# Tap transforms and gate sums inside products, the last token tile's output ahead of its state, the first output weights split three steps sooner

## What was changed

The four tap transforms move from behind the first q, k, v unit into it, ahead of its k-tiles 2, 4, 6 and 7. The gate sums move from behind the thirteenth unit into it, one token tile's pair ahead of each of the k-tiles 2 to 6 and the last sum ahead of k-tile 7; only that last one still waits for GpSimd's `gx`. In the scan of the last token tile VectorE evacuates the output (`with_gate`) before it updates the state, not after. In `ORDER` the first `w` step stands ahead of the last `a` step and of the first two `s` steps of the last tile, on all engines.

```diff
--- before.py
+++ after.py
@@ -194,7 +194,7 @@
 ORDER = (
     "pqpqpqttttapqpqpqpbqpgpagbppaabbpazgbpabaabpgbababbaafbaqfbabababaaabafqqabbfbbababfafbbfbaqabzb"
     "fabbqqabbzqaazbtzbbabcfabpazbaafbaabbsasabaabaabsbtsaappaasbbaasbasabbapppbabaabpbabbacbstbabaab"
-    "aabaabbsatazsaabaazbaabaabscaabtabasbaabsababaasbsstaassaaacansasasasswsshhhwssshww"
+    "aabaabbsatazsaabaazbaabaabscaabtabasbaabsababaasbsstaassaaacansasaswasssshhhwssshww"
 )
 
 
@@ -739,14 +739,14 @@
                     pe.wait_ge(x_ready, k + 1)
                     pass_over(k, w_hi, x_lo, 2, lambda u: None)
 
-            def product(u, slot, kt, xh, xl, k_sem=None, k_base=0, lo=0, out=None, halfway=None):
+            def product(u, slot, kt, xh, xl, k_sem=None, k_base=0, lo=0, out=None, between_k={}):
 
                 w_half = half_of(lo)
 
                 pe.wait_ge(w_lo_ready, u + 1)
                 for k in range(kt):
-                    if halfway is not None and k == KT - 1:
-                        halfway()
+                    if k in between_k:
+                        between_k[k]()
                     if k_sem is not None:
                         pe.wait_ge(k_sem, k_base + k + 1)
                     for n, (w, x) in enumerate(((w_hi, xh), (w_hi, xl), (w_lo, xh))):
@@ -755,7 +755,7 @@
                             last = nc.tensor.matmul(ps[:, slot if out is None else out, half, 0:w_half], w[:, slot, k, :],
                                                     x[:, k, a:a + w_half],
                                                     start=(k == 0 and n == 0), stop=(k == kt - 1 and n == 2),
-                                                    skip_group_check=halfway is not None)
+                                                    skip_group_check=bool(between_k))
                 last.then_inc(unit_done, 1)
 
             def mean_square(stage, u, lo=0):
@@ -884,7 +884,7 @@
                 u0 = parts[0].u
                 if stage == 0:
                     first_pair()
-                    product(u0 + 2, 2, KT, x_hi, x_lo, halfway=first_mean)
+                    product(u0 + 2, 2, KT, x_hi, x_lo, between_k={KT - 1: first_mean})
                     product(u0 + 3, 3, KT, x_hi, x_lo)
                 for j in range(4 if stage else 0):
                     u = u0 + j
@@ -952,14 +952,16 @@
 
             ident = m("ident")
 
-            def tap_transforms():
-
-                pe.wait_ge(dft_in, 16)
-                pe.wait_ge(psum_free, U_QKV)
-                for q, (kind, part) in enumerate((k, a) for k in "ps" for a in "ab"):
-                    n = BLOCKS[0 if kind == "p" else -2][2]
-                    last = mm(bank(4 + q)[0:n, :], d(f"tap_{part}_{kind}", CW), d("conv_w", CW))
-                last.then_inc(taps_ps, 1)
+            def tap_transform(q):
+
+                kind, part = "ps"[q // 2], "ab"[q % 2]
+                n = BLOCKS[0 if kind == "p" else -2][2]
+                if q == 0:
+                    pe.wait_ge(dft_in, 16)
+                    pe.wait_ge(psum_free, U_QKV)
+                ins = mm(bank(4 + q)[0:n, :], d(f"tap_{part}_{kind}", CW), d("conv_w", CW))
+                if q == 3:
+                    ins.then_inc(taps_ps, 1)
 
             def window_in(b):
 
@@ -997,8 +999,6 @@
 
             def between(i):
 
-                if i == 0:
-                    tap_transforms()
                 if 1 <= i < 1 + NBLK:
                     window_in(i - 1)
                 if 2 <= i < 2 + NBLK:
@@ -1006,15 +1006,18 @@
                 if 3 <= i < 3 + NBLK:
                     window_out(i - 3)
 
-            def gate_sums():
-
-                pe.wait_ge(s["gx_ready"], 1)
-                for t, (c0, n) in enumerate(TILES):
-                    g = gate["g"][0:n, t, :]
-                    mm(bank(7)[:, H * t:H * (t + 1)], tile_mask("incl", t, cols=P), g)
-                    mm(bank(7)[:, H * (NT + t):H * (NT + t + 1)], ones[:] if t else mask[0:n, MASK["same4"]], g)
-                mm(bank(7)[:, 2 * NT * H:2 * NT * H + H * NG], ones[0:n0, :],
-                   gx[0:n0].rearrange("p h g -> p (h g)")).then_inc(s["gsum_ps"], 1)
+            def gate_sum(t):
+
+                if t == NT:
+                    pe.wait_ge(s["gx_ready"], 1)
+                    mm(bank(7)[:, 2 * NT * H:2 * NT * H + H * NG], ones[0:n0, :],
+                       gx[0:n0].rearrange("p h g -> p (h g)")).then_inc(s["gsum_ps"], 1)
+                    return
+                pe.wait_ge(gates_ready, 1)
+                n = TILES[t][1]
+                g = gate["g"][0:n, t, :]
+                mm(bank(7)[:, H * t:H * (t + 1)], tile_mask("incl", t, cols=P), g)
+                mm(bank(7)[:, H * (NT + t):H * (NT + t + 1)], ones[:] if t else mask[0:n, MASK["same4"]], g)
 
             def norm_sums(t, b0, b1):
 
@@ -1038,10 +1041,14 @@
             for i in range(NQ + H):
                 u = U_QKV + i
                 pe.wait_ge(psum_free, u - 3 if i < 2 else u - 1)
-                product(u, u % 4, KT, x_hi, x_lo, out=u % 2)
+                inside = {}
+                if i == 0:
+                    inside = {k: lambda q=q: tap_transform(q) for q, k in enumerate((2, 4, 6, 7))}
+                if i == NQ:
+                    inside = {t + 2: lambda t=t: gate_sum(t) for t in range(NT + 1)}
+                product(u, u % 4, KT, x_hi, x_lo, out=u % 2, between_k=inside)
                 between(i)
                 if i == NQ:
-                    gate_sums()
                     norm_sums(0, 4, 5)
                 if i == NQ + 1:
                     norm_sums(1, 4, 5)
@@ -2449,6 +2456,14 @@
                 dve.wait_ge(s["o_factor"], t + 1)
                 V.tensor_tensor(qo[:, :, cols], qo[:, :, cols], h4(work[:, 3, :], n), ALU.mult).then_inc(s["o_ready"], 1)
 
+            def new_state_of(t):
+                dve.wait_ge(s["s_ps"], t + 1)
+                dve.wait_ge(s["s_ready"], t)
+                for hd in range(H):
+                    last = V.scalar_tensor_tensor(S[:, hd, 0, :], S[:, hd, 0, :], f_all[:, t, hd:hd + 1],
+                                                  heads(6, P)[:, hd, :], ALU.mult, ALU.add)
+                last.then_inc(s["s_ready"], 1)
+
             def scan(t, i):
                 c0, n = TILES[t]
                 cols = slice(c0, c0 + n)
@@ -2462,15 +2477,13 @@
                         dve.wait_ge(s["att4_ps"], 1)
                     V.tensor_tensor(VN[:], U_[p][:], heads(6, P), ALU.add).then_inc(s["vn_ready"], 1)
                 if i == 3:
-                    dve.wait_ge(s["s_ps"], t + 1)
-                    dve.wait_ge(s["s_ready"], t)
-                    for hd in range(H):
-                        last = V.scalar_tensor_tensor(S[:, hd, 0, :], S[:, hd, 0, :], f_all[:, t, hd:hd + 1],
-                                                      heads(6, P)[:, hd, :], ALU.mult, ALU.add)
-                    last.then_inc(s["s_ready"], 1)
+                    if t < 4:
+                        new_state_of(t)
                     dve.wait_ge(z_ready, H)
                     dve.wait_ge(s["osq_ready"], t + 1)
                     with_gate(t, heads(7, n), cols).then_inc(s["o_evac"], 1)
+                    if t == 4:
+                        new_state_of(t)
                 if i == 6:
                     dve.wait_ge(s["o_evac"], t + 1)
                     normed(t, cols, n)
```

## The computation

```python
p = rmsnorm(h) @ w_in          # q|k|v (12 x 128) | z (4 x 128) | beta | alpha | conv value, conv gate
qkv = silu(causal_dwconv([s_qkv, qkv_pre], qkv_conv_w))             # width 4
g = -exp(a_log) * softplus(a_raw + dt_bias)                          # gates, one a head and token
# gated delta rule, over tiles of tokens; gc is the running sum of g in a tile
v_new = u_c - w_c @ s
o = (q * exp(gc)) @ s + att @ v_new
s = s * exp(g_last) + (k * exp(g_last - gc)).T @ v_new
o = rmsnorm(o, o_norm) * silu(z)
c = silu(rmsnorm(causal_dwconv([s_conv, val * sigmoid(gate)], conv_w) + conv_b))   # width 31
h = h + concat(o, c) @ w_out
```

## Where the time went without the edit

| | us |
|---|---|
| median of three runs | 1208.45 |
| lowest, highest | 1207.03, 1209.76 |
| the profiled execution, its own time | 1213.22 |
| its span in the trace | 1211.1 |
| PE busy | 1194.6 (99%) |
| PEld busy | 1167.1 (96%) |
| DVE busy | 787.3 (65%) |
| ACT busy | 515.8 (43%) |

### Its profile

One profiled execution on the slowest core, in us unless ns is written; L12 is line 12 of the kernel. 1 busy time (PEld: TensorE's weight loads), 2 busy tenths in 40 slices (PEclk: granted clock), 3 DMA queues, 4 the chain that ended last, 5 costly groups with the idle time before them and its releaser, 6 DMA issues.

```text
span 1211.1 us, 21067 instructions
## 1 busy us (share of the span) xinstructions
PE 1194.6 (99%) x8832; PEld 1167.1 (96%) x8832; DVE 787.3 (65%) x1155; ACT 515.8 (43%) x820; POOL 75.2 (6%) x58
## 2 busy tenths in 40 slices
PE   9999999999999999999999998999999999999997
PEld 9999999999999998999989897999999999999997
DVE  6897565767566644666447786537785667675764
ACT  6345343535344542333443444433444344353355
POOL 0000000000000300000125210220000000000003
PEclk9999999999999999999999999999999999999999
DMA  5322212222223422111600002322123131222112
GB/s 189 127 86 73 105 61 96 88 105 79 96 79 109 127 73 79 60 53 54 125 4 1 1 2 88 117 84 88 53 105 109 72 116 62 96 104 105 70 71 78
DMA packets 39212, 99.68 MB, mean 82 GB/s; under 512 B 12112, under 2 KB 15568, under 8 KB 39120
## 3 DMA queue, kind: packets, MB, share of 16 engines
q1 hardware_dynamic: 38064, 96.00, 23.5%
q10 hardware_dynamic: 1056, 2.36, 0.5%
HBM read 92.91 MB, written 5.44 MB: 81 GB/s over the span
## 4 chain that ended last, share of the span: by engine, by line
PE 96%; DVE 2%; ACT 1%; issue 1%; DMA 0%; POOLq 0%; DVEq 0%; POOL 0%; SPq 0%
PE ps L839 34%; PE ps L806 21%; PE ps L755 20%; PE ps L951 12%; PE ps L1329 4%; PE ps L719 1%; PE ps L1135 1%; PE ps L1343 1%; PE ps L1241 1%; ACT x_hi L1411 1%; DVE w_lo L1906 1%; DVE h L1968 1%; PE ps L921 0%; PE ps L973 0%; DMA h<-x_t 0%
## 5 line engine op out<-in xcount | busy, mean ns | idle before, releaser
L839 PE MATMUL ps<-x_hi,s_hi 128*128 128x296 f32 (+1 forms) x576 | 171.2, 297 | 0.2
L839 PE MATMUL ps<-x_hi,s_lo 128*128 128x296 f32 (+1 forms) x576 | 170.9, 297 | 0.0
L839 PE MATMUL ps<-x_lo,s_hi 128*128 128x296 f32 (+1 forms) x576 | 170.9, 297 | 0.0
L755 PE MATMUL ps<-x_hi,w_hi 128*128 128x296 f32 (+1 forms) x608 | 136.8, 306 | 0.3 <-DVE x_lo L1911 0.3
L755 PE MATMUL ps<-x_lo,w_hi 128*128 128x296 f32 (+1 forms) x608 | 133.0, 300 | 0.0
L755 PE MATMUL ps<-x_hi,w_lo 128*128 128x296 f32 (+1 forms) x608 | 132.5, 299 | 0.0
L839 PE MATMUL ps<-t_hi,s_hi 128*128 128x296 f32 (+1 forms) x432 | 128.3, 297 | 0.0
L839 PE MATMUL ps<-t_hi,s_lo 128*128 128x296 f32 (+1 forms) x432 | 128.1, 297 | 0.0
L839 PE MATMUL ps<-t_lo,s_hi 128*128 128x296 f32 (+1 forms) x432 | 128.0, 296 | 0.0
L2005 DVE TENSOR_TENSOR s_lo<-s_sum,s_hi 128x1024 fp32r<-128x1024 f32 x72 | 88.2, 1225 | 44.2 <-ACT s_hi L1398 41.5
L839 PEld LDWEIGHTS ps<-x_hi,s_hi 128*128 128x128 f32 x576 | 108.4, 188 | 0.6 <-issue 0.6
(11 more groups left out here) (316 smaller groups left out, 2558.8 us busy)
## 6 DMA issues: line engine op xcount, KB each, us to landing
raw<-weights SPq DMA_DIRECT2D x150, 512.0 KB, 3.4
raw<-weights SPq DMA_DIRECT2D x16, 384.0 KB, 3.5
S<-states SPq DMA_DIRECT2D x1, 2048.0 KB, 11.8
new_state<-S ACTq DMA_DIRECT2D x1, 2048.0 KB, 6.9
y_t<-h SPq DMA_DIRECT2D x4, 336.0 KB, 2.3
h<-x_t SPq DMA_DIRECT2D x4, 296.0 KB, 4.7
h<-x_t SPq DMA_DIRECT2D x2, 592.0 KB, 7.5
raw<-weights SPq DMA_DIRECT2D x4, 256.0 KB, 5.2
```

The lines of the kernel that those rows point to most:

```text
L755: last = nc.tensor.matmul(ps[:, slot if out is None else out, half, 0:w_half], w[:, slot, k, :], x[:, k, a:a + w_half], start=(k == 0 and ...
L839: last = nc.tensor.matmul(out, w[:, k, :], x[:, k, :], start=(start and k == 0 and r == 0), stop=(k == KT // 2 - 1 and r == 2), skip_group ...
```

## Expected

The prediction took TensorE to bound the mixer, busy nearly throughout. Its terms, 3.4 + 1.7 - 0.5 + 1.8 + 1.4 + 0.7 = 8.5 us off 1208.45, gave 1200.0 us, range 1196.5 to 1204.5.

## On the chip

New time over old: 0.997, so close to no change.

| | before | after |
|---|---|---|
| executions timed together | 16 | 16 |
| median, us | 1209.15 | 1205.42 |
| lowest, highest, us | 1206.81, 1210.46 | 1203.75, 1207.13 |
| the profiled execution, its own time | 1213.22 | 1204.99 |
| its span in the trace | 1211.1 | 1203.2 |

The ratio is 0.997, with a 95% interval of 0.9962 to 0.9978: faster by 3.7 us. The forecast was 1200.0 us, with 1196.5 as the lower and 1204.5 as the upper bound, so the direction was right and the size was not. The two traces, however, differ by 7.9 us, twice what the timed executions do.

The account below looks back on a forecast made before the run.

Parts of the forecast that it names:

- The dealing gives back 3.4 and 1.7 us of low clock.: Behind the tap transforms and the gate sums: small matmuls dealt among k-tiles keep the clock up, saving 3.4 and 1.7 us.
- The dealing costs 0.5 us.: On TensorE: the small matmuls remain, and more changes between them and full products may cost 0.5 us.
- The two waits of TensorE at the end of the scan give 1.8 us (for `w_lo`) and 1.4 us (for `qo`), and the clock behind them 0.7.: Scan's end: earlier split saves 1.8 us, output before state 1.4; of up to 1.7 us low clock, 0.7 is counted.
- The new wait on VectorE that the forecast allowed 1.0 us for: Ahead of the normalisation: VectorE's state updates, head splits and second weight split in a row may make PE wait; 0.7 of 1.7 counted.
- The second FFN just starts earlier.: Behind the mixer: the second FFN only begins sooner, with no gain or loss of its own in the sum.
- the forecast's 8.5 us: Whole kernel: the total predicted saving, 3.4 + 1.7 - 0.5 + 1.8 + 1.4 + 0.7 us, taken off 1208.45 us.

## Review

### Why the change gave 3.7 us and not 8.5

The main cause of the measured gain is the end of the scan. With the output of the last token tile ahead of its state and the first output weights split sooner, and nothing else, the kernel ran at 0.9975 of the time before (0.9965 to 0.9986), 3.0 us; the whole change ran at 0.997 (0.9962 to 0.9978), 3.7 us. Both dealings together without it ran at 0.9999 (0.9986 to 1.0012). That the forecast had the direction right it owes to this third part.

**The dealing gives back 3.4 and 1.7 us of low clock.** This is the step of the forecast that failed. The forecast read from one trace of the kernel before that TensorE's granted clock was 0.72 over 12 us behind the tap transforms and 0.79 over 8 us behind the gate sums. That was true of that execution, and the dealing does remove it: the trace after has 1.00 in both places. But that execution took 1213.2 us, against a median of 1208.45 of the three timed runs then known (1209.15 of all sixteen), and the forecast took that execution's losses off the median. How much low clock an execution has changes from one to the next. Of 81 executions of the kernel before, only 5 lay above 1211 us, 38 at 1209.4 to 1210.5 and 22 at 1206.5 to 1207.5, and the mean granted clock rose from 0.991 to 0.997 in that order. Five traces have the tap transforms in one closed block; the table has the distance from the start of the block to the next transposes. In the three dealt ones 36 of the unit's 48 product matmuls (6.56 us in all) also lie behind the first piece; their 4.9 us are taken off there:

```
kernel                                     us      clock in 478 to 490 us
before, two traces                    13.4, 13.4        0.72
gate sums dealt; scan end changed     11.8, 11.8        0.86
all but the tap dealing                  10.3           1.00
dealt (three traces)                  16.4 - 4.9 = 11.4 1.00
```

Dealing is thus 1.9 us faster than a closed block with the long low clock, 0.4 faster than one with the short, and 1.1 slower than one with none. The two dealings together, with the scan's end left as it was, gave nothing that can be measured (0.9999). Behind the gate sums the low clock is in the two traces of before, and absent in the two of other kernels that leave the gate sums closed. Both traces of before are of the rare kind above 1211 us; a second trace did not warn of it, the timed executions do.

Where the low clock begins differs too. Read in windows of half a microsecond, it begins 2.9 and 3.1 us after the first tap matmul in the two traces with the long low stretch (0.72), and 3.3 and 4.3 us after it in the two with the short one (0.86). The Trainium skill, page "TensorE: Matmul & The Clock Gate", section "What's actually happening", states that the window over which the chip watches TensorE's activity is free-running and does not restart when the kernel does. By that, the same code meets it at another point in each execution; the different beginnings and the levels of the timed executions agree with it, but that it is the cause is not shown.

**The dealing costs 0.5 us.** Mis-sized. The four tap pieces take 4.99 us of TensorE where the closed block, in a trace without low clock there, takes 3.83: 1.2 us more. For the gate sums no such cost is to be seen: their 22 matmuls take 2.4 us closed and, dealt, 7.37 us with 36 product matmuls of 4.92 in between, 2.45.

**The two waits of TensorE at the end of the scan give 1.8 us (for `w_lo`) and 1.4 us (for `qo`), and the clock behind them 0.7.** The sum of 3.9 was close. The traces give 4.2 us: from the norm sum of the tile ahead of the last to the first `out_half` matmul 7.15 us became 4.94 (2.2 off), from there to the normalisation's sum 5.71 became 4.94 (0.8 off, as 0.7 us of the wait and a new 0.2 us wait for `v_new` remain), and from there to the first output matmul of the heads 8.11 became 6.89 (1.2 off, the low clock). By the timed executions it is 3.0 us, with 4.2 at the edge of the interval. The new wait on VectorE that the forecast allowed 1.0 us for did not matter: TensorE had no wait between 750 and 775 us that the profile lists. All five traces with the long waits have low clock at the scan's end, all three without them have none. In four of the five it begins as the wait for `qo` ends or up to 1.1 us later, as the forecast had it. In the fifth, with both dealings and the old scan end, it does not: the clock first falls at 740.5 us, 4.4 us ahead of the first long wait, falls again behind the wait for `w_lo`, and is 1.00 behind the wait for `qo`. So the waits are not the whole cause of the low clock there, and that shortening them always removes it is not shown. The two halves of this part, the earlier split and the output ahead of the state, were separated only in the traces, not by runs.

**The second FFN just starts earlier.** Right: the traces differ by 7.95 us at the first output matmul of the heads and by 7.9 at the end.

The pieces add up for the commonest execution of before (about 1209.8 us), if it is made up as the trace with the gate sums dealt, whose execution took 1209.96: 0.4 for the dealt taps with the short low clock, nothing for the gate sums, 4.2 for the scan's end give 1205.2; the commonest after are at 1205.0 to 1205.8. For the fastest kind of before (1206.9) they do not add up. If it had no low clock at the taps, +1.1 - 4.2 would give 1203.8, which the two fastest after did take; but the scan's end alone would then give 1206.9 - 4.2 = 1202.7, and the lowest of its twelve executions took 1204.07, though 22 of the 81 of before are of the fastest kind. With the waits alone (2.2 + 0.8 = 3.0 us) it would be 1203.9. No trace of before of that kind was taken, so where it has its low clock stays open. From the profiled execution's own 1213.2 us the forecast's 8.5 us lead to 1204.7, where the profiled execution after took 1205.0: the terms described that execution, not the median. Even there the traces give 7.9 us and not 8.5: up to the norm sum 3.75 us where the forecast had 4.6, behind it 4.2 where it had 3.9.

It also stays open why the clock falls in one execution and not in the next, and whether dealing the taps is worth anything on average: undone within the whole change it made no difference that can be measured (0.9969 against 0.997), alone it made the kernel 1.4 parts in a thousand slower.

### What to carry to other kernels

Compare the profiled execution's own time with the timed ones before taking any loss from its trace: here it was 4 us above the median, and those 4 us were low clock that most executions do not have. A wait of the bounding engine is a safer gain than a stretch of low clock: the two waits of 1.97 us at the scan's end are in all five traces of kernels that leave them, while the low clock differed in size and place. And splitting a block of small matmuls among large ones can have a price of its own at each join: 0.3 us for each of the tap pieces, none to be seen for the gate sums.

### What the runs showed of the hardware

- The granted clock can fall although TensorE is busy throughout: it fell 2.9 us into a closed block of eight matmuls of 31 rows and 512 columns, and PE was busy 12.00 of 12 us at a mean clock of 0.72. The same block had 0.86 in two other traces and 1.00 in a fifth. Between full products the same matmuls in pairs left it at 1.00 in all three traces.
- The same wait is followed by low clock in one execution and not in the next. The wait of 2.2 us for `d_kg`, which no kernel here changes, has 0.86 over the window from 624 to 636 us in six of eight traces and 1.00 in two, among them the one with only the scan's end changed.
- The clock can also fall ahead of the long waits: with both dealings and the old scan end it fell at 740.5 us, where TensorE had waited only 0.24, 0.57 and 0.42 us in the 4 us before.
- Small matmuls of 4 and 36 columns cost the same in a block as between products (2.4 and 2.45 us for 22), those of 31 rows and 512 columns do not (3.83 and 4.99 us for eight).
